# Constants loaded beside the first products, narrower bias slabs, and transposes taken one beat later

## What was changed

The block of constants is gone. Their loads leave from ScalarE's queue at the head of the block of first products, and their products and turns stand between the first products. The bias lines have 640 columns instead of 2048, the slabs 512 instead of 1024, and each slab lies in a buffer of its own. The first tile's queries stay in SBUF, in the buffer that later holds the final gain, instead of going through memory. The keys of tiles 3 to 7 are turned in beats 105 and 108 of the turn before; key and query turns of two halves lie in beats of their own. ScalarE's copy of a turned block (the take) stands one beat after the turn.

```diff
-SLABW = 2 * SEQ - P
+
+SLAB = 512
+SLAB_AT = SEQ - SLAB
+LINE = SLAB + P
...
+TURNED_EARLY = 3
...
-    dist_d = dram("dist_d", (HA + 1, RELW))
-    slab_d = dram("slab_d", (HA + 1, P, SEQ))
+    dist_d = dram("dist_d", (HA + 1, LINE))
+    slab_d = dram("slab_d", (HA + 1, P, SLAB))
...
-            with nc.Block() as block:
-                @block.sync
-                def _(sp):
-                    sp.dma_start(table[:], a["mask_rows"]).then_inc(s_mask, 16)
-                    sp.dma_start(hot[:], a["distance_onehot"]).then_inc(s_tab, 16)
-
-                    sp.wait_ge(s_mask, 16)
-                    sp.dma_start(table[0:BUCKETS, 0:HA], a["rel_bias"], allow_slow_non_contiguous=True).then_inc(s_tab, 16)
-                    sp.dma_start(subk[:], a["peer_sub_keys"][0].rearrange("h c n e -> n h c e")).then_inc(s_subk, 16)
-                    for n, name in enumerate(("lambda_q1", "lambda_k1", "lambda_q2", "lambda_k2")):
-                        sp.dma_start(lams[:, n, :], a[name][0:1, :].broadcast_to([P, 64])).then_inc(s_lam, 16)
-                    sp.dma_start(gain_mix[:], a["norm_mix"][0:1, :].broadcast_to([P, D])).then_inc(s_gain, 16)
-                    sp.dma_start(gain_sub[:], a["subln_gain"][0:1, :].broadcast_to([P, P])).then_inc(s_gain, 16)
-
-                    sp.wait_ge(s_dcopy, 4)
-                    sp.dma_start(dist_d[:, :], dist[:]).then_inc(s_store, 16)
-                    sp.wait_ge(s_store, 16)
-                    sp.wait_ge(s_gain, 32)
...
+            slab = val[:, 3:6, :].rearrange("p a (b c) -> p (a b) c", c=SLAB)
+
+            hot = val[0:BUCKETS + 2, 6, 0:LINE]
+            lams = gain_ffn[:, 0:256].rearrange("p (n e) -> p n e", e=64)
+            prod = gain_ffn[:, 256:384].rearrange("p (n e) -> p n e", e=64)
+            dist = gain_ffn[0:HA + 1, 384:384 + LINE]
+            subk = keyT[:, :, FIRST * P:(FIRST + 1) * P].rearrange("p h (c e) -> p h c e", c=2)
...
+            direct = [n for n in range(NU) if n // FIRST in (2, 5)]
+            asked = [n for n in range(NU) if n // FIRST in (0, 3) and n % FIRST == 0]
+            passing = [n for n in range(NU) if n not in direct and n not in asked]
+
+            FLIP_AT = 3
...
+                if n in asked:
+                    return gain_fin[:, (c // 3) * CH:(c // 3 + 1) * CH]
...
+                    pool.dma_start(slab[:, j, :], bass.AP(tensor=dist_d.tensor, offset=j * LINE,
+                                                          ap=[[1, P], [1, SLAB]])).then_inc(s_climb, 16)
...
+                    pool.memset(ident[:], 0.0).then_inc(s_zero, 1)
+                    pool.wait_ge(s_zero, 1)
+                    pool.affine_select(out=ident[:], in_=ident[:], compare_op=ALU.not_equal, fill=1.0,
+                                       base=0, pattern=[[-1, P]], channel_multiplier=1).then_inc(s_ident, 1)
+                    pool.memset(eps_t[:], EPS).then_inc(s_eps, 1)
                     pool.memset(flip[:], 0.0).then_inc(s_flip, 1)
                     pool.wait_ge(s_flip, 1)
                     pool.affine_select(out=flip[:], in_=flip[:], compare_op=ALU.not_equal, fill=1.0,
                                        base=1 - P, pattern=[[1, P]], channel_multiplier=1).then_inc(s_flip, 1)
-                    load_climb(pool, 0)
-                    load_climb(pool, 1)
+                    pool.memset(subkT[:], 0.0).then_inc(s_zero, 1)
+                    pool.wait_ge(s_dcopy, 2)
+                    pool.dma_start(dist_d[:, :], dist).then_inc(s_store, 16)
+                    pool.wait_ge(s_store, 16)
+                    for j in range(NSL):
+                        load_climb(pool, j)
                     for n in range(NU):
                         c, t = n // FIRST, n % FIRST
-                        pool.wait_ge(s_ev, n + 1)
-                        m = pool.dma_start(projected(c, t), unit_out(n))
-                        if n in passing:
-                            m.then_inc(s_st[passing.index(n) % 3], 16)
-                        else:
-                            m.then_inc(s_out, 16)
-                        if n in SLAB_OUT_AT:
-                            j = SLAB_OUT_AT.index(n)
-                            store_slab(pool, j)
-                            if j + 2 < NSL:
-                                load_climb(pool, j + 2)
+                        if n not in asked:
+                            pool.wait_ge(s_ev, n + 1)
+                            m = pool.dma_start(projected(c, t), unit_out(n))
+                            if n in passing:
+                                m.then_inc(s_st[passing.index(n) % 3], 16)
+                            else:
+                                m.then_inc(s_out, 16)
+                        if t == FIRST - 1 and 0 <= c - FLIP_AT - 1 < NSL:
+                            store_slab(pool, c - FLIP_AT - 1)
...
+                    act.dma_start(gain_mix[:], a["norm_mix"][0:1, :].broadcast_to([P, D])).then_inc(s_gain, 16)
+                    act.dma_start(hot, a["distance_onehot"][:, SLAB_AT:SLAB_AT + LINE]).then_inc(s_tab, 16)
+                    act.dma_start(table[0:BUCKETS, 0:HA], a["rel_bias"], allow_slow_non_contiguous=True).then_inc(s_tab, 16)
+                    act.dma_start(table[0:BUCKETS, HA:HA + 1], a["mask_rows"][0:BUCKETS, HA:HA + 1],
+                                  allow_slow_non_contiguous=True).then_inc(s_tab, 16)
+                    act.dma_start(table[BUCKETS:BUCKETS + 2, :], a["mask_rows"][BUCKETS:BUCKETS + 2, :]).then_inc(s_tab, 16)
+                    for c in range(2):
+                        act.dma_start(subk[:, :, c, :], a["peer_sub_keys"][0, :, c].rearrange("h n e -> n h e")).then_inc(s_subk, 16)
+                    for n, name in enumerate(("lambda_q1", "lambda_k1", "lambda_q2", "lambda_k2")):
+                        act.dma_start(lams[:, n, :], a[name][0:1, :].broadcast_to([P, 64])).then_inc(s_lam, 16)
+                    act.dma_start(gain_sub[:], a["subln_gain"][0:1, :].broadcast_to([P, P])).then_inc(s_gsub, 16)
                     root(0)
                     root(1)
...
+                    def bias_lines():
+                        pe.wait_ge(s_tab, 64)
+                        for n in range(2):
+                            cols = slice(n * CH, min((n + 1) * CH, LINE))
+                            nc.tensor.matmul(ps[0:HA + 1, 6 + n, 0:cols.stop - cols.start], table[:], hot[:, cols],
+                                             start=True, stop=True).then_inc(s_dist, 1)
+
+                    def turn_sub_keys():
+                        pe.wait_ge(s_dcopy, 2)
+                        pe.wait_ge(s_subk, 32)
+                        for h in range(PH):
+                            nc.tensor.transpose(ps[:, 6 + h // 4, (h % 4) * P:(h % 4 + 1) * P],
+                                                subk[:, h].rearrange("n c e -> n (c e)"), ident[:]).then_inc(s_skT, 1)
+
                     def flip_rows(j):
                         if j == 0:
                             pe.wait_ge(s_flip, 2)
-                        pe.wait_ge(s_climb[j % 2], 16 * (j // 2 + 1))
-                        for c in range(2):
-                            if j:
-                                pe.wait_ge(s_slab, 2 * (j - 1) + c + 1)
-                            nc.tensor.matmul(ps[:, 6 + c, :], flip[:], climb[:, j % 2, c * CH:(c + 1) * CH],
-                                             start=True, stop=True).then_inc(s_flipped, 1)
-
+                            pe.wait_ge(s_skc, 2)
+                            pe.wait_ge(s_climb, 16 * NSL)
+                        if j >= 2:
+                            pe.wait_ge(s_slab, j - 1)
+                        nc.tensor.matmul(ps[:, 6 + j % 2, :], flip[:], slab[:, j, :], start=True, stop=True).then_inc(s_flipped, 1)
+
+                    pe.wait_ge(s_ident, 1)
                     turn_x(0)
                     turn_x(1)
                     for n in range(NU):
+                        c = n // FIRST
                         product(n)
                         if FIRST <= n + 1 < NT:
                             turn_x(n + 1)
                         if n - 1 in keyed:
                             turn_keys(n - 1)
-                        if n in FLIP_AT:
-                            flip_rows(FLIP_AT.index(n))
+                        if n % FIRST == FIRST - 1:
+                            if c == 0:
+                                bias_lines()
+                            if c == 1:
+                                turn_sub_keys()
+                            if 0 <= c - FLIP_AT < NSL:
+                                flip_rows(c - FLIP_AT)
...
-            at(0, "keys")
-            at(0, "queries")
+
+
+            for g in range(2):
+                at(0, "keys", 0, g)
+                at(0, "take_keys", 0, g)
+            for g in range(2):
+                at(2 * g, "queries", g)
+                at(2 * g + 1, "take_queries", g)
...
                 at(b + 7, "turn", u, 0, 0)
```

(202 more changed lines are left out.)

11 lines of the change are left out of this document (4 added, 7 removed).

## The computation

```python
xn = rms_norm(h, norm_mix)
qa, ka, va, qb, kb, vb, ga, gb = split(xn @ w_in)        # 1024 -> 5120
o_a = diff_attention(qa, ka, va, t5_bias(rel, rel_bias), rel >= 0, lam)   # 4 heads, q1|q2 of 64
o_b = stick_breaking_attention(qb, kb, vb, rel > 0)                       # 8 heads of 64
h = h + (sigmoid(ga) * (rms_norm(o_a) @ w_pa) + sigmoid(gb) * (o_b @ w_pb)) @ w_out
x = rms_norm(h, norm_ffn)
s = einsum(x @ w_q, sub_keys)                  # 8 heads, two lists of 128 scores
idx, g = two-level top 16 of s                 # 8 x 16 rows a token
act = gelu(einsum('td,thkd->thk', x, u_tab[idx]))
h = h + einsum('thk,thkd->td', g * act, v_tab[idx])
y = rms_norm(h, norm_final)
# outputs: y of prompt and sample, and ka, va, kb, vb of both
```

## Baseline

| | |
|---|---|
| median of 3 runs | 3692.86 us |
| lowest, highest | 3683.88, 3696.28 us |
| profiled execution, its own time | 3685.23 us |
| its span | 3683.4 us |
| PE, DVE, ACT, POOL busy | 78%, 72%, 25%, 63% |
| moved | 1371.89 MB, mean 372 GB/s |
| chain that ended last | POOL 24%, DMA 18%, PE 16%, issue 10%, DVE 7% |

### Its profile

The page is one execution under the profiler, slowest core; times in us unless marked ns, Lnnn a source line. Parts: engine busy times, 40 slices in busy tenths (PEclk is TensorE's granted clock), DMA queues, the critical chain, the costliest instruction groups (busy, mean ns, idle before and its releaser), DMA issues.

```text
span 3683.4 us, 28399 instructions
## 1 busy us (share of the span) xinstructions
PE 2875.4 (78%) x7680; PEld 1303.8 (35%) x7680; DVE 2670.0 (72%) x5564; ACT 931.5 (25%) x1844; POOL 2318.9 (63%) x2217
## 2 busy tenths in 40 slices
PE   6889978968798667777777778778788778778655
PEld 4644433423333333233324332443244323333211
DVE  4314687879787867797779777977897776668775
ACT  4331321112122312232223222422243223312110
POOL 0100466667667766777677767776777676676775
PEclk9999999989898889988998999889999998889978
DMA  6633799999999999999999999999999999999998
GB/s 209 234 129 125 273 410 419 413 416 398 419 417 387 393 399 404 412 374 398 404 411 373 402 411 414 366 382 415 419 367 394 404 409 383 365 376 416 401 405 352
DMA packets 407937, 1371.89 MB, mean 372 GB/s; under 512 B 47805, under 2 KB 52029, under 8 KB 406589
## 3 DMA queue, kind: packets, MB, share of 16 engines
q0 software_dynamic: 316384, 1151.48, 78.9%
q1 hardware_dynamic: 67812, 174.29, 12.7%
q10 hardware_dynamic: 23584, 44.31, 3.2%
HBM read 1340.23 MB, written 29.66 MB: 372 GB/s over the span
## 4 chain that ended last, share of the span: by engine, by line
POOL 24%; DMA 18%; PE 16%; issue 10%; DVE 7%; ACT 2%; SPq 1%; DVEq 0%; ACTq 0%
POOL t_ring L1230 24%; DMA t_ring<-in_peer_v,t_idx 10%; PE ps L1316 6%; PE ps L1476 5%; DMA t_ring<-in_peer_u,t_idx 3%; DVE t_ring L2026 2%; DVE t_acc L2047 2%; DMA t_big<-in_w_out 2%; DMA t_big<-in_peer_w_query 2%; PE ps L1460 2%; PE ps L1258 1%; DMA keyT<-in_cache_k_sb 1%; DMA keyT<-in_w_out 1%; ACT t_pTr L1503 1%; SPq L1127 1%
## 5 line engine op out<-in xcount | busy, mean ns | idle before, releaser
L1230 POOL DMA_INDIRECT t_ring<-in_peer_u,t_idx x1088 | 1133.5, 1042 | 784.1 <-issue 271.5
L1476 PE MATMUL ps<-t_ring,t_diag 128*128 128x512 f32 (+1 forms) x2472 | 1291.0, 650 | 426.3 <-DMA t_ring<-in_peer_v,t_idx 399.7
L1230 POOL DMA_INDIRECT t_ring<-in_peer_v,t_idx x1088 | 1166.0, 1072 | 399.5 <-issue 283.0
L2026 DVE CUSTOM_DVE_ANT_0 t_ring<-t_ring,ps 128x1024 f32<-128x1024 f32 x960 | 1163.0, 1214 | 341.0 <-DMA t_ring<-in_peer_u,t_idx 336.1
L1476 PEld LDWEIGHTS ps<-t_ring,t_diag 128*128 128x128 f32 (+1 forms) x2472 | 449.2, 198 | 1156.7 <-DMA t_ring<-in_peer_v,t_idx 735.0
L2047 DVE SCALAR_TENSOR_TENSOR t_acc<-t_ring,t_wgt,t_acc 128x1024 f32<-128x1024 f32 x469 | 603.7, 1287 | 118.1 <-DMA t_ring<-in_peer_v,t_idx 108.1
L1460 PE MATMUL ps<-val,keyT 128*128 128x512 f32 x800 | 390.4, 625 | 54.2 <-DMA val<-in_w_in 39.5
L1316 PE MATMUL ps<-t_big,t_pTr 128*128 128x512 f32 x732 | 367.5, 646 | 63.7 <-DMA t_big<-in_w_out 22.4
L1666 ACT ACTIVATE t_diag<-ident,t_wgt 128x128 f32<-128x128 f32 x583 | 224.2, 399 | 509.4 <-PE ps L1476 482.6
L1503 ACT COPY t_pTr<-ps 128x512 f32<-128x512 f32 (+3 forms) x216 | 111.0, 514 | 642.7 <-PE ps L1258 642.7
L1316 PEld LDWEIGHTS ps<-t_big,t_pTr 128*128 128x128 f32 x732 | 144.6, 206 | 277.0 <-issue 155.9
(11 more groups left out here) (226 smaller groups left out, 2274.0 us busy)
## 6 DMA issues: line engine op xcount, KB each, us to landing
t_big<-in_peer_w_query SPq DMA_DIRECT2D x72, 512.0 KB, 7.8
t_big<-in_w_out SPq DMA_DIRECT2D x70, 512.0 KB, 7.9
val<-in_w_in ACTq DMA_DIRECT2D x52, 512.0 KB, 9.7
wraw<-in_w_in SPq DMA_DIRECT2D x40, 512.0 KB, 5.8
t_ring<-in_peer_u,t_idx POOLq DMA_INDIRECT x1088, 7.7
t_ring<-in_peer_v,t_idx POOLq DMA_INDIRECT x1088, 7.7
t_big<-in_w_proj_sb SPq DMA_DIRECT2D x24, 512.0 KB, 9.4
proj_d<-val ACTq DMA_DIRECT2D x36, 256.0 KB, 5.9
```

The costliest lines, as they stand in the source:

```text
L1230: pool.indirect_dma_start(row(kind, e, s), None, table, bass.IndirectOffsetOnAxis(ap=idx[:, e % 2, s:s + 1], axis=0)).then_inc(s_ring[g % ...
L1476: m = nc.tensor.matmul(ps[0:n, c, :], diag[:, v_place[e, s] % NDG, 0:n], row("v", e, s)[:, c * CH:(c + 1) * CH], start=v_first(e, s), stop ...
L2026: nc.vector.tensor_tensor_reduce(out=row("u", e, s), in0=row("u", e, s), in1=x_row, scale=1.0, scalar=0.0, op0=ALU.mult, op1=ALU.add, accu ...
```

## Timing with the edit

The edit hardly moved the run time (+0.5%).

The changed kernel takes 3706.94 us (median of 23 runs, 3699.19 to 3719.69) against 3692.56 us before (23 runs, 3677.7 to 3703.21). The ratio is 1.005, 95% interval 1.0038 to 1.0061: slower by half a per cent, where 3661 us was forecast.

What follows compares the result with a forecast made beforehand. The prediction took constants at the start, then TensorE in the first products, then transfers from about 450 us on as bounds. It summed 14 + 3 + 3 + 12 = 32 us off 3692.86: 3661 us, range 3632 to 3683.

Steps and rivals of the forecast that it cites:

- the rate of the transfers: From about 450 us on, transfers bound the kernel, at 419 GB/s beside the routing and 353 in attention.
- The start: Before the first products: the first tile's rows, asked for only at 21.59 us, go out at once; 14 us won.
- half as many flips of the bias slabs: First products: five products of 512 columns fall away, 8.7 us; bias lines and sub-key turns add about 5.7; 3 us won.
- first queries that stay in SBUF: The first queries' round trip through memory goes; estimated 3 us won.
- The beats: At a tile's first beat, earlier key turns and later takes end most waiting; 2 us for each of six tiles, 12.
- The way to end slower: Attention: each value product waits for its take, 96 maps by 0.5 us less the start; near 3710 us, slower 0.07.
- The sum: Whole kernel: 14 + 3 + 3 + 12 = 32 us off 3692.86, about 3661; faster 0.85.

## Afterwards

### Why the prediction was wrong

**The main cause.** The change deletes an unused constant of four bytes a partition. That moved every later buffer by 32 bytes, and with them the ring, the nine buffers that take the fetched table rows, off a multiple of 256 bytes. Rows of 4 KB landed there at 409 instead of 419 GB/s while the transfer engines were full, and the stretch of fetches took 44 us longer. With the four bytes allocated again and nothing else altered, the changed kernel took 3660.82 us instead of 3706.94. The kernel before, with only those four bytes and the instruction that fills them left out, took 3731.56 us; as it stands, it took 3689.84 beside these runs. With two unused pieces of memory that moved the ring alone back to a multiple of 256, the changed kernel took 3647.95 us. VectorE's dot products, which read the ring, took a mean of 1214 ns before and 1215 after, so it is the landing that slowed, not the reading.

**The step that failed.** The prediction took the rate of the transfers, 419 GB/s beside the routing, as a constant of the kernel: a bound that the change leaves as it is. It counted the engines' work that the change moves, and did not ask where the buffers come to lie. The rate fell to 409. The fetches fill nine tenths of the span, so the 44 us that the lower rate cost outweigh the 22 us by which the first fetch came earlier.

**The start: 14 us for constants loaded beside the first products, 3 for half as many flips of the bias slabs, 3 for first queries that stay in SBUF.** Right in mechanism and nearly in size as a whole: 20 us were forecast, and the first fetch of table rows came 22.3 us earlier (377.3 to 355.0). The first product started 12.5 us earlier (43.14 to 30.68). ScalarE did stand behind its own issues, one of them for 5.47 us, and began the squares of the first tile at 16.39 instead of 24.80 us. The rest came in the first products and the hand-over to attention: from the first product to the first scaled query it took 147.3 us before (43.14 to 190.4) and 134.4 after (30.68 to 165.1), twice the 6 us counted. Some 3 us went again between there and the first fetch. Which part of the gain is the flips' and which the queries' was not measured apart.

**The beats: 12 us for keys turned ahead and for ScalarE's copies of turned blocks (the takes) one beat later.** Wrong: no gain that the runs can show. The wait was there, 10.10 us of ScalarE and 16.9 us between the starts of two diagonals, and the change did cut the latter to 9.3. But the prediction put the wait down as lost transfers. In the changed kernel with the old beats and the four bytes back, the transfers ran at 418 and 419 GB/s through that very wait, and GpSimd went on issuing fetches every 1.24 us; the dip behind it (363 GB/s) was there with the new beats as well (372). That kernel took 3656.75 us, the one with the new beats and the four bytes back 3660.82.

**The way to end slower.** The forecast named value products that wait for their take in the same beat, with about 3710 us. By its own terms, 96 times 0.5 us less the 20 us of the start, it comes to some 3721. The measured 3706.94 lies near the time named, but the cause is another: with the same beats and only four bytes more the kernel took 3660.82 us. A time that agrees with a rival does not prove it.

**The sum.** Start and beats together were forecast to give 32 us and a time of 3661; without the shift of the ring the kernel took 3660.82, 29.0 less than the kernel before beside it. The agreement is partly luck: the beats' 12 us were not there. In the profiled execution with the four bytes back the first fetch came 25.3 us earlier (377.3 to 352.0) where 20 were forecast, and the fetching stretch was 3.5 us shorter (3285.7 to 3282.2); how much of either is spread is not known.

### What to carry to other kernels

Where a kernel is bound by transfers, compare the addresses of the buffers that they land in before and after a change; a deleted scalar can move them all. Put such buffers on a multiple of 256 bytes by an explicit pad, as the run did that moved the ring alone (3647.95 instead of 3706.94 us), so that they don't hang on what lies ahead of them. And a stall of an engine is worth time only if the bound resource falls idle in it: read the rate of the transfers in the stall itself.

### What the runs showed of the hardware

Fetched rows of 4 KB that land in SBUF at a multiple of 256 bytes ran at 419 to 420 GB/s with the transfer engines full. At 64, 128 and 224 bytes above such a multiple they ran at 408 to 409 GB/s, 2.4% less, whatever the distance; other distances were not tried. Other buffers at the odd place did not show in the time: with the ring alone at a multiple of 256, the kernel was no slower than with all buffers there (3647.95 against 3660.82 us).

The Trainium skill, "DMA: Bandwidth & Descriptors", section "How a descriptor splits into AXI transactions", says that a descriptor, the order for one piece of a transfer, is cut into transactions at multiples of 256 bytes, and that one which does not start at such a multiple also fetches the unused bytes below its start, which cost beats of 32 bytes all the same. It tells of reading; the runs agree in kind on the side where the rows land. By that page's way of counting, a row of 4 KB would need 130, 132 and 135 beats instead of 128 at 64, 128 and 224 bytes above, an estimate of 1.6, 3.1 and 5.5%; the runs show 2.4% at all three, so here the measurement decides: a start off the multiple has a price, and the distance none that shows. Whether the additional transaction is what costs it, no run here shows.
